# A hybrid decoder layer on eight cores: warm-up products, row factors in pieces, the head of attention and the output queues

## Chip, cores and metric

The kernel runs on all 8 cores of one Trainium2 chip. Each core computes 128 of the 1,024 tokens by itself; nothing is exchanged between cores. The metric is the device time of one execution in microseconds, which is that of the slowest core. Cores 0 to 3 are one die, cores 4 to 7 the other.

## What is computed

One decoder layer, in f32. Inputs are x (1024 x 1024), an embedding p (1024 x 256), positions and the weights:

```python
h = rms_norm(x, g_pre_mix);  z = h @ w_in          # q, k, v, gate | c_q, c_kv, k_pe
# retention: 8 heads of 64, rotary q and k, decay per head, then group norm per head
y_ret = silu(g_r) * group_norm(retention(q_r, k_r, v_r)) * g_ret_gn
# MLA: low-rank q and kv, rotary part of 32, causal softmax
y_mla = causal_attention(q_m, k_m, v_m)
x = x + rms_norm(concat(y_ret, y_mla) @ w_o, g_post_mix)
u = causal_depthwise_conv(rms_norm(x, g_pre_ffn) @ w_up, conv_w, conv_b)
f = (gelu(gate) * up) @ w_down
x = x + rms_norm(f, g_post_ffn)
e = (p @ w_ple) * sigmoid(x @ w_ple_gate + b_ple_gate)
out = x + rms_norm(e, g_post_ple)
```

## The kernel before

Five programs are written by hand, one for each of SP (all loads), POOL, ACT, DVE and PE; they meet only through semaphores, and each engine works through its own program in order. Every core sees its own 128 tokens as the last of a window of 1,024 slots.

**Start.** The slots' keys, values and latents are products of x with three column blocks of w_in. Both factors are split into a high part (fp32r, by ACT) and the rest (by POOL or DVE), and each product is three passes (PASSES). The first two slot tiles go together through k = 0 to 7 while w_in is still coming (first_tiles, L1452); the others follow one at a time (slots, L1473). slots(2) waits until ACT and DVE have read tile 0. Ahead of them, keep_warm(WARM_UP) puts 12 products of ones (24 passes) on PE (L1541). The semaphore x_first_hi counts ACT's copies of x for the first two tiles.

**Attention.** For each of 8 heads and the halo, PE makes the scores (score(n), L1665), DVE their negated maximum (top(n), L1251), ACT the exponential with its sum (softmax(n), L875), DVE the reciprocal (invert(n)), POOL the scaling; PE turns the probabilities (turn_probs, L1691), ACT and DVE copy them in two parts, and PE sums the latents for pairs of heads (attend). The retention group's work is slotted between: score_slots(pair) on PE (L1601) needs the padded queries (q_pad, L1210) for pair 0, and for the others that DVE has masked the pair before (mask_sT). Dictionaries named retention (PE, L1724), early and late (DVE, L1269) say at which head n each step stands. score(n) waits for the exponential of head n - 2, whose banks it takes. ACT's last function before the first Exp is Silu (L851).

**FFN.** All weights but w_kvl are units of 512 KB, which SP loads in order into a ring of 10 (unit, L553); unit u is issued once PE has finished unit u - 10. FF_ORDER has the gate and the up unit of tile j and then the down unit of tile j - 3, for 22 tiles. ACT and DVE split the down units and the eight units of w_ple_gate into two parts (part_hi, part_lo; MOVING lists them). The row factors g_post_ffn, b_ple_gate and g_post_ple go to all 128 partitions by one DMA (1,536 KB) before unit U_PGATE + 4 (L617). POOL, DVE and PE wait for it (L705, L1377, L1858 on).

**End.** ACT sums the squares of the FFN output (L990), DVE multiplies it by the first factor (L1388) and makes total_row (L1380), POOL the power -0.5 (L703), DVE x2 (L1393). PE turns x2 and multiplies it by w_ple_gate (gate, L1856); then come sigmoid, product, norm, and four column blocks of the output (L1428), each stored by SP (L621).

Of the kernel before, what the change touches and what calls it, by code (L numbers as in the profile page):

```python
# [19 lines left out]
P = 128  # L20
# [5 lines left out]
HEADS = 8  # L26
HEAD_DIM = 64
# [9 lines left out]

WARM_UP = 12
X1_WAIT = 4
F_WAIT = 4  # L40

# [6 lines left out]
PAIRS = HEADS // 2  # L48
FF_TILES = D_FF // P
HALO = 2  # L50
OWN_TOKENS = SEQ // CORES
OWN = HALO + OWN_TOKENS
# [4 lines left out]
QUARTERS = KD // 2  # L57
# [20 lines left out]
ALU = mybir.AluOpType  # L78
ACT = mybir.ActivationFunctionType
# [12 lines left out]
U_FF = U_PLE + KE  # L92
# [9 lines left out]


MOVING = [U_FF + FF_ORDER.index(("down", _j)) for _j in range(FF_TILES)] + [U_PGATE + _k for _k in range(KD)]
PARTS = 7
# [419 lines left out]
def column_block(ap, i):  # L525

    return ap[:, i * COLS:(i + 1) * COLS]
# [12 lines left out]
def halves(ap):  # L540

    return ap[:, 0:2 * OWN].rearrange("p (z n) -> p z n", z=2)
# [7 lines left out]
def sync_program(sp, m):  # L550
# [62 lines left out]
    for u in range(RING, UNITS):  # L613
        if u == U_PGATE + 4:

            sp.wait_ge(s.mix_sum, 1)
            sp.dma_start(m.row_gains, io.row_gains.partition_broadcast(P)).then_inc(s.row_gains_in, 16)  # L617
        unit(u)
    for i in range(QUARTERS):
        sp.wait_ge(s.out_ready, i + 1)  # L620
        sp.dma_start(column_block(io.out, i), column_block(m.out, i)).then_inc(s.out_stored, 16)  # L621
# [3 lines left out]
def pool_program(pool, m):  # L625
# [78 lines left out]

    pool.wait_ge(s.row_gains_in, 16)  # L705
    rstd_row(0, s.f_rstd)
# [7 lines left out]
def scalar_program(act, m):  # L714
# [134 lines left out]
    for half, u in enumerate((U_GATE, U_GATE_2)):  # L849
        act.wait_ge(s.unit_done, u + 2)  # L850
        act.activation(m.silu[:, 2 * half:2 * half + 2, :], halves(ps[:, 3 + half, :]), ACT.Silu).then_inc(s.silu_done, 1)  # L851

    def copy_o(half):
# [151 lines left out]
    def square_e(i):  # L1005
        act.wait_ge(s.e_ready, i + 1)
        act.activation(column_block(m.f_gained, i), column_block(m.e, i), ACT.Square, scale=D_MODEL ** -0.5, accum_out=m.sum_e[:, i:i + 1]).then_inc(s.e_sq, 1)

    sigmoid(0)
    for i in range(1, QUARTERS):  # L1010
        sigmoid(i)
        square_e(i - 1)
    square_e(QUARTERS - 1)


def vector_program(dve, m):
# [150 lines left out]
    def mask_sT(pair):  # L1167

        dve.wait_ge(s.sT_done, pair + 1)
        before = m.consts[:, K_BEFORE:K_BEFORE + 2 * OWN].rearrange("p (t n) -> p t n", t=2)  # L1170
        for z in range(2):
            dve.tensor_tensor(m.s_T[:, pair, :, z * OWN:(z + 1) * OWN], halves(ps[:, SCORE_BANKS[z], :]), before, ALU.mult).then_inc(s.sT_ready, 1)
# [32 lines left out]
    own(dve.tensor_tensor(m.q_cos, m.q_cos, m.q_sin, ALU.add))  # L1205
    dve.wait_ge(s.pads, 3)
    inner = m.consts[:, K_INNER:K_INNER + PAIRS * OWN].rearrange("p (r n) -> p r n", r=PAIRS)
    for z in range(2):
        rows = slice(z * HEAD_DIM, (z + 1) * HEAD_DIM)
        dve.tensor_tensor(m.q_pad[rows, :, z, :], m.q_cos[rows], inner[rows], ALU.mult).then_inc(s.q_ready, 1)  # L1210

# [51 lines left out]
    def copy_probs(n):  # L1263
        for c in range(2):
# [3 lines left out]

    early = {1: [lambda: mask_sT(0)], 2: [lambda: mask_sT(1)], 3: [lambda: mask_sT(3)],  # L1269
             6: [lambda: centre_o(0), lambda: centre_o(1)], 7: [lambda: variance(1)]}  # L1270
    late = {2: [gather_halo, lambda: mask_sT(2)],
            7: [refine_o, lambda: gate_o(0)], 8: [lambda: gate_o(1)]}
    for n in range(HEADS + 2):
        if 1 <= n <= HEADS + 1:
            invert(n - 1)
        if n == HEADS - 1:
            variance(0)
        if n <= HEADS:
            top(n)
        for step in early.get(n, []):  # L1280
            step()
        if 0 <= n - 2 < HEADS:
            copy_probs(n - 2)
        for step in late.get(n, []):
            step()
# [49 lines left out]
    def part_lo(i):  # L1335
        dve.wait_ge(s.part_hi, i + 1)
        dve.tensor_tensor(m.parts[1][i % PARTS], m.ring[:, MOVING[i] % RING, :], m.parts[0][i % PARTS].bitcast(F32),  # L1337
                          ALU.subtract).then_inc(s.part_lo, 1)
# [27 lines left out]
    for j in range(FF_TILES):  # L1366
# [5 lines left out]
        if j == FF_TILES - 2:  # L1372
            part_lo(j)
    part_lo(FF_TILES)


    dve.wait_ge(s.row_gains_in, 16)  # L1377

# [3 lines left out]
    for c in range(2):  # L1382
        if c == 1:
            part_lo(FF_TILES + 1)
        dve.wait_ge(s.f_sq, c + 1)
        if c == 1:
            add_total(0, m.sum_f[:, 1:2], m.sum_f[:, 0:1])
        dve.tensor_tensor(column_half(m.f_gained, c), ps[:, 4 + c, :], column_half(m.row_gains[:, 0, :], c), ALU.mult).then_inc(s.f_gained, 1)  # L1388
# [43 lines left out]
def tensor_program(pe, m):  # L1432
# [102 lines left out]
    def keep_warm(count):  # L1535

        for _ in range(count):
            pe.matmul(ps[:, 7, 0:P], m.ones, m.ones, start=True, stop=True)

    pe.wait_ge(s.filled, 1)  # L1540
    keep_warm(WARM_UP)  # L1541
    first_tiles()
    for t in range(2, TILES):
# [173 lines left out]
    def attend_halo():  # L1717
        pe.wait_ge(s.pT_halo, 2)
        pe.wait_ge(s.av_copied, PAIRS)
        for t in range(TILES):  # L1720
            last = pe.matmul(ps[:, 6, 0:HEADS * HALO], m.lat[:, t, :], m.halo_T[:, t, :], start=(t == 0), stop=(t == TILES - 1))
        last.then_inc(s.av_done, 1)

    retention = {1: [lambda: score_slots(0)], 2: [lambda: score_slots(1), lambda: score_slots(2)], 3: [lambda: score_slots(3)],  # L1724
                 4: [lambda: (retain(0), retain(1))], 5: [lambda: (retain(2), retain(3))],
# [139 lines left out]

    keep_warm(F_WAIT)
    pe.wait_ge(s.row_gains_in, 16)
    add_bias(2)
# [135 lines left out]
```

## Time and profile before

| | us |
|---|---|
| timed runs | 382.25 and 403.1, median 392.67 |
| the profiled execution's own time | 382.74 |
| its span on the slowest core (core 2) | 381.0 |
| spans of the other cores | 372.3 to 379.4 |
| PE busy | 363.0 (95%) |
| DVE / ACT / POOL busy | 216.5 / 157.5 / 68.3 |

The page shows the slowest core. PE, DVE, ACT and POOL are the four computing engines; PEld is the weight load of PE, SP the engine that issues loads. Busy time of PE is modelled, since products are pipelined. The granted clock is the share of full speed that PE's clock was given. The chain of work that ended last is followed back from the last instruction, at each step to what released it.

### The profile page before, as it was taken

Reading aid. Unit: us, or ns where it says so; the run is one execution under the profiler, and the core shown is the slowest. Engines: PE = TensorE matmul, PEld = TensorE weight load, DVE = VectorE, ACT = ScalarE, POOL = GpSimd, SP = SyncE. Lnnn points to the kernel's source line nnn. Section 1 sums busy time; section 2 is a strip of 40 time slices with the busy share of each in tenths; the row PEclk is TensorE's granted clock in tenths of the full one; section 3 lists DMA queues with packets and bytes.
Section 4 is the critical chain, followed back from the end, with each engine's and each line's share of the span. In section 5 each row is a group of like instructions: output and inputs, shape, how many; then the busy total and the mean of one; then the engine's idle time right before and its main releaser. Section 6 shows DMA issues by size and latency. Waiting matters only on the chain.

```text
span 381.0 us, 7412 instructions; the slowest of 8 cores (372.3 to 381.0 us)
## 1 busy us (share of the span) xinstructions
PE 363.0 (95%) x2422; PEld 333.8 (88%) x2422; DVE 216.5 (57%) x471; ACT 157.5 (41%) x325; POOL 68.3 (18%) x105
## 2 busy tenths in 40 slices
PE   5999999999999999699999999999999999999692
PEld 5899999999999999578799979999999999998492
DVE  0798873563321437564680364875565565666574
ACT  3665531351211326544551245544334243356353
POOL 2323772550531700221220000000000000000002
PEclk9699999999999989999999989888888888888798
DMA  6996997302001777100000899888879788779601
GB/s 161 323 331 198 285 321 275 110 13 99 2 0 41 235 246 221 48 2 0 3 3 0 224 308 343 255 280 263 278 268 265 270 278 276 255 255 249 248 1 55
DMA packets 19909, 69.44 MB, mean 182 GB/s; under 512 B 2208, under 2 KB 3616, under 8 KB 19744
## 3 DMA queue, kind: packets, MB, share of 16 engines
q1 hardware_dynamic: 19584, 68.36, 56.5%
q10 hardware_dynamic: 288, 0.61, 0.7%
q8 instruction: 20, 0.33, 0.4%
q14 instruction: 17, 0.14, 0.1%
HBM read 68.44 MB, written 0.52 MB: 181 GB/s over the span
## 4 chain that ended last, share of the span: by engine, by line
PE 86%; DMA 5%; DVE 3%; issue 2%; ACT 2%; DVEq 0%; POOLq 0%; ACTq 0%; POOL 0%; SPq 0%
PE banks L1449 28%; PE banks L1532 27%; PE banks L1824 7%; PE banks L1731 4%; DMA row_gains<-in_row_gains 3%; PE banks L1713 3%; PE banks L1857 3%; PE banks L1698 2%; PE banks L1688 2%; DMA w_raw<-in_w_kvl 2%; PE banks L1802 1%; DVE neg_top L1255 1%; PE banks L1506 1%; PE banks L1590 1%; ACT probs L881 1%
## 5 line engine op out<-in xcount | busy, mean ns | idle before, releaser
L1532 PEld LDWEIGHTS banks<-h_own,unit_ring 128*128 128x128 f32 x864 | 116.2, 216 | 1.8
L1532 PE MATMUL banks<-h_own,unit_ring 128*128 128x130 f32 x864 | 117.0, 301 | 0.0
L1449 PE MATMUL banks<-w_kvl,x_part 128*128 128x336 f32 (+1 forms) x504 | 95.5, 351 | 3.0 <-ACT w_kvl L721 3.0
L1449 PEld LDWEIGHTS banks<-w_kvl,x_part 128*128 128x128 f32 x504 | 85.8, 194 | 11.4 <-issue 3.5
L1824 PE MATMUL banks<-part,ffn_inner 128*128 128x512 f32 x88 | 30.9, 447 | 0.0
L1346 DVE SCALAR_TENSOR_TENSOR conv_acc<-up_normed,gains,conv_acc 128x128 f32<-128x128 f32 x88 | 25.1, 345 | 1.4 <-ACT conv_acc L967 1.4
L703 POOL TENSOR_TENSOR rstd_row<-total_row,neghalf 128x1 f32<-128x1 f32 x2 | 1.1, 553 | 135.1 <-DVE total_row L1380 135.1
L1082 DVE SCALAR_TENSOR_TENSOR rope_products<-banks,rstd_x,rope_cos 128x512 f32<-128x512 f32 x8 | 6.0, 751 | 33.2 <-PE banks L1449 32.8
L958 ACT ACTIVATE part<-unit_ring 128x1024 fp32r<-128x1024 f32 x18 | 18.6, 1050 | 13.9 <-DMA unit_ring<-in_units 11.1
L967 ACT ACTIVATE conv_acc<-up_normed,gains 128x128 f32<-128x128 f32 x44 | 19.3, 485 | 11.1 <-DVE up_normed L1333 10.6
L752 ACT ACTIVATE lat_raw<-banks,rstd_x 128x160 f32<-128x160 f32 x8 | 3.2, 396 | 49.9 <-PE banks L1449 49.9
L1333 DVE TENSOR_TENSOR up_normed<-banks,norm_own 128x260 f32<-128x260 f32 x22 | 9.4, 428 | 22.7 <-PE banks L1532 22.6
L1023 DVE SCALAR_TENSOR_TENSOR w_kvl<-w_raw,w_kvl 128x592 fp32r<-128x592 f32 x16 | 14.6, 924 | 11.6 <-ACT w_kvl L721 11.6
L1824 PEld LDWEIGHTS banks<-part,ffn_inner 128*128 128x128 f32 x88 | 18.5, 219 | 2.6
L694 POOL TENSOR_SCALAR probs<-probs,inverse 128x1024 f32<-128x1024 f32 (+1 forms) x9 | 10.1, 1124 | 57.7 <-DVE inverse L1261 57.7
L958 ACT ACTIVATE part_rows<-unit_ring 128x1024 fp32r<-128x1024 f32 x12 | 12.5, 1054 | 15.1 <-DMA unit_ring<-in_units 12.2
L1824 PE MATMUL banks<-part_rows,ffn_inner 128*128 128x512 f32 x44 | 17.9, 449 | 0.0
L974 ACT ACTIVATE gelu<-conv_acc 128x128 f32<-128x128 f32 x22 | 6.8, 310 | 25.8 <-DVE conv_acc L1346 25.7
L1337 DVE TENSOR_TENSOR part<-unit_ring,part 128x1024 fp32r<-128x1024 f32 x13 | 15.8, 1218 | 0.8 <-ACT part L958 0.7
L1337 DVE TENSOR_TENSOR part<-unit_ring,part_rows 128x1024 fp32r<-128x1024 f32 x12 | 14.6, 1220 | 2.9 <-ACT part_rows L958 2.7
L1731 PE MATMUL banks<-mix,unit_ring 128*128 128x130 f32 x128 | 15.8, 281 | 0.0
L1267 DVE TENSOR_TENSOR probs_T<-banks,probs_T 128x512 fp32r<-128x512 f32 x16 | 10.3, 685 | 9.3 <-ACT probs_T L892 9.3
(228 smaller groups left out, 563.5 us busy)
## 6 DMA issues: line engine op xcount, KB each, us to landing
unit_ring<-in_units SPq DMA_DIRECT2D x98, 512.0 KB, 5.2
w_raw<-in_w_kvl SPq DMA_DIRECT2D x7, 596.0 KB, 12.3
x_row<-in_x_rows SPq DMA_DIRECT2D x8, 512.0 KB, 8.1
x_raw<-in_x_turned SPq DMA_DIRECT2D x6, 512.0 KB, 6.4
row_gains<-in_row_gains SPq DMA_DIRECT2D x1, 1536.0 KB, 12.9
mask_raw<-in_masks SPq DMA_DIRECT2D x1, 640.0 KB, 4.3
consts<-in_consts SPq DMA_DIRECT2D x1, 582.0 KB, 10.7
x_own<-in_x_own SPq DMA_DIRECT2D x1, 520.0 KB, 9.7
```

The lines of the kernel that those rows point to most:

```text
L958: act.activation(m.parts[0][i % PARTS], m.ring[:, u % RING, :], ACT.Copy).then_inc(s.part_hi, 1)
L967: act.activation(m.acc[:, j % 2, i, :], m.up[:, j % 2, i, HALO:OWN], ACT.Identity, scale=m.gains[:, C_TAP2 + c:C_TAP2 + c + 1], bias=m.gai ...
L1023: dve.scalar_tensor_tensor(m.w[1][:, k, cols], m.w_raw[:, k, cols], m.w_in[:, k, 0:1], m.w[0][:, k, cols].bitcast(F32), ALU.mult, ALU.subt ...
L1267: dve.tensor_tensor(m.prob_T[1][:, tiles, n % 2, :], src, m.prob_T[0][:, tiles, n % 2, :].bitcast(F32), ALU.subtract).then_inc(s.pT_lo, 1)
L1337: dve.tensor_tensor(m.parts[1][i % PARTS], m.ring[:, MOVING[i] % RING, :], m.parts[0][i % PARTS].bitcast(F32), ALU.subtract).then_inc(s.pa ...
L1346: return dve.scalar_tensor_tensor(acc, z[:, i, HALO - back:OWN - back], m.gains[:, tap + c:tap + c + 1], acc, ALU.mult, ALU.add)
L1449: last = pe.matmul(out, m.x[xi][t][:, k, :], m.w[wi][:, k, a:b], start=(k == 0 and xi + wi == 0), stop=(k == KD - 1 and (xi, wi) == end))
L1532: last = pe.matmul(out, w[:, k, :], acts[:, k, :], start=(k == 0), stop=(k == KD - 1))
L1713: last = pe.matmul(ps[:, 6, 0:2 * P], m.lat_parts[a][:, t, :], m.prob_T[b][:, t, :, :], start=(t == 0 and a + b == 0), stop=(t == TILES - ...
L1731: return pe.matmul(ps[:, MIX_BANKS[b // 2], (b % 2) * OWN:(b % 2 + 1) * OWN], w[:, k * P:(k + 1) * P], m.mix[:, k, :], start=(k == 0 and b ...
L1824: last = pe.matmul(ps[:, 4 + c, :], m.f[a][:, j % F_SLOTS, :], column_half(m.parts[b][j % PARTS], c), start=(j == 0 and a + b == 0), stop= ...
L1857: return pe.matmul(ps[:, 4 + q, 0:COLS], m.x2_T[a][:, k, :], column_block(m.parts[b][(FF_TILES + k) % PARTS], q), start=False, stop=(k == ...
```

## The change

- After the 12 warm-up products PE waits for ACT's first two copies of x and makes 5 more (WARM_MORE).
- The row factors are loaded one by one (512 KB each) before units U_FF + 21, U_FF + 33 and U_FF + 45 (the gate units of tiles 8, 12 and 16). The semaphore then counts to 48. The host stacks them as 3 x 1024.
- F_WAIT, the warm-up products between the FFN and the gate stage, goes from 4 to 2. DVE's part_lo(FF_TILES + 1) stands before the wait for the row factors and no longer between the two halves of the FFN output.
- ACT makes a one-element Exp after the second Silu.
- DVE pads the queries after the first maximum (early at n = 0) and takes the maximum of head 1 before the reciprocal of head 0. mask_sT(2) moves from late at n = 2 to early at n = 3, mask_sT(3) from early to late at n = 3; on PE score_slots(2) moves from n = 2 to n = 3.
- SP stores output blocks 0 and 2, ACT blocks 1 and 3.

```diff
+WARM_MORE = 5
-F_WAIT = 4
+F_WAIT = 2
+ROW_GAINS_AT = tuple(U_FF + 3 * _n for _n in (7, 11, 15))
...
     for u in range(RING, UNITS):
-        if u == U_PGATE + 4:
+        if u in ROW_GAINS_AT:
+            g = ROW_GAINS_AT.index(u)
             sp.wait_ge(s.mix_sum, 1)
-            sp.dma_start(m.row_gains, io.row_gains.partition_broadcast(P)).then_inc(s.row_gains_in, 16)
+            sp.dma_start(m.row_gains[:, g, :], io.row_gains[g].partition_broadcast(P)).then_inc(s.row_gains_in, 16)
         unit(u)
-    for i in range(QUARTERS):
+    for i in range(0, QUARTERS, 2):
         sp.wait_ge(s.out_ready, i + 1)
...
-    pool.wait_ge(s.row_gains_in, 16)
+    pool.wait_ge(s.row_gains_in, 48)
...
         act.activation(m.silu[:, 2 * half:2 * half + 2, :], halves(ps[:, 3 + half, :]), ACT.Silu).then_inc(s.silu_done, 1)
+    own(act.activation(m.lat_junk[:, 0:1], m.ones[:, 0:1], ACT.Exp))
...
     square_e(QUARTERS - 1)
+    for i in range(1, QUARTERS, 2):
+        act.wait_ge(s.out_ready, i + 1)
+        act.dma_start(column_block(m.io.out, i), column_block(m.out, i)).then_inc(s.out_stored, 16)
...
-    early = {1: [lambda: mask_sT(0)], 2: [lambda: mask_sT(1)], 3: [lambda: mask_sT(3)],
+    early = {0: [pad_queries], 1: [lambda: mask_sT(0)], 2: [lambda: mask_sT(1)], 3: [lambda: mask_sT(2)],
              6: [lambda: centre_o(0), lambda: centre_o(1)], 7: [lambda: variance(1)]}
-    late = {2: [gather_halo, lambda: mask_sT(2)],
+    late = {2: [gather_halo], 3: [lambda: mask_sT(3)],
             7: [refine_o, lambda: gate_o(0)], 8: [lambda: gate_o(1)]}
     for n in range(HEADS + 2):
+        if n == 1:
+            top(n)
         if 1 <= n <= HEADS + 1:
             invert(n - 1)
...
-        if n <= HEADS:
+        if n <= HEADS and n != 1:
             top(n)
...
     part_lo(FF_TILES)
-    dve.wait_ge(s.row_gains_in, 16)
+    part_lo(FF_TILES + 1)
+    dve.wait_ge(s.row_gains_in, 48)
...
     for c in range(2):
-        if c == 1:
-            part_lo(FF_TILES + 1)
         dve.wait_ge(s.f_sq, c + 1)
...
     keep_warm(WARM_UP)
+    pe.wait_ge(s.x_first_hi, 2)
+    keep_warm(WARM_MORE)
     first_tiles()
...
-    retention = {1: [lambda: score_slots(0)], 2: [lambda: score_slots(1), lambda: score_slots(2)], 3: [lambda: score_slots(3)],
+    retention = {1: [lambda: score_slots(0)], 2: [lambda: score_slots(1)], 3: [lambda: score_slots(2), lambda: score_slots(3)],
...
     keep_warm(F_WAIT)
-    pe.wait_ge(s.row_gains_in, 16)
+    pe.wait_ge(s.row_gains_in, 48)
```

## Rows read from the trace of the kernel before

**Rows 1.** Spans and mean granted clock of the cores

```profile
core 0: 379.4 us, clock 0.917
...
core 2: 381.0 us, clock 0.903
```

**Rows 2.** The chain that ended last, core 2: start us, us, what

```profile
342.46 12.88 DMA row_gains<-in_row_gains
```

**Rows 3.** Timeline of core 2, end of the FFN to the end: start, us, engine, line

```profile
350.27 1.22 DVE L1337 TENSOR_TENSOR part<-unit_ring,part 128x1024 fp32r<-128x1024 f32 x1
...
353.14 0.19 ACT L990 ACTIVATION_READ_ACCUMULATOR ple_sigmoid<-banks 128x1 f32 x1
...
357.24 0.21 DVE L1380 TENSOR_SCALAR total_row<-sum_f 128x1 f32<-128x1 f32 x1
...
376.96 1.67 DVE L1428 SCALAR_TENSOR_TENSOR out_rows<-ple_gained,rstd_row,x 128x256 f32<-128x256 f32 x4 [0.86 <-POOL rstd_row L703]
377.51 1.81 SPq L621 DMA_DIRECT2D out<-out_rows  x4
```

**Rows 4.** Timeline of core 2 at attention's head (in brackets: idle before, and releaser)

```profile
150.86 1.42 DVE L1210 TENSOR_TENSOR q_pad<-q_cos,consts 64x520 f32<-64x520 f32 x2 [0.53 <-DVE q_cos L1205]
...
152.32 1.23 DVE L1255 TENSOR_REDUCE neg_top<-banks 128x1 f32<-128x1024 f32 x1
...
153.62 1.28 ACT L881 ACT_TABLE_LOAD   x1 [3.40 <-DVE neg_top L1255]
...
156.26 0.47 PE L1682 MATMUL banks<-pe_T,qp_rows 128*128 128x512 f32 x1 [1.95 <-ACT probs L881]
```

**Rows 5.** Stretches of core 2: from:to, us, engines' busy time, PEclk, DMA share, GB/s

```profile
9.00:15.00 6.00, 5.86 (x17) 5.05 (x18) 3.70 (x5) 4.10 (x6) 2.56 (x3) 0.50 0.96 307
...
357.00:363.80 6.80, 5.17 (x23) 4.59 (x23) 5.74 (x11) 3.19 (x5) 0.56 (x1) 0.51 0.40 164
```

**Rows 6.** Timeline of core 2 at the start and before slots(2)

```profile
1.42 4.73 PE L1538 MATMUL banks<-ones 128*128 128x128 f32 x24 [1.42 <-POOL ones L628]
...
7.97 0.42 ACT L727 ACTIVATE x_part<-x_second 128x256 fp32r<-128x256 f32 x1 [0.87 <-DMA x_second<-in_x_turned]
...
9.14 13.14 PE L1449 MATMUL banks<-w_kvl,x_part 128*128 128x512 f32 x55 [3.00 <-ACT w_kvl L721]
...
35.12 0.29 ACT L798 ACTIVATE identR<-consts 128x128 fp32r<-128x128 f32 x1
...
36.46 0.40 ACT L752 ACTIVATE lat_raw<-banks,rstd_x 128x160 f32<-128x160 f32 x1 [1.04 <-PE banks L1449]
```

**Rows 7.** Timeline of core 0 at slots(2) and from the FFN's end

```profile
37.92 0.78 PE L1449 MATMUL banks<-w_kvl,x_third 128*128 128x512 f32 x3 [0.65 <-ACT v_rows L758]
...
353.18 0.20 ACT L990 ACTIVATION_READ_ACCUMULATOR ple_sigmoid<-banks 128x1 f32 x1
...
356.83 0.21 DVE L1380 TENSOR_SCALAR total_row<-sum_f 128x1 f32<-128x1 f32 x1
...
375.27 1.67 DVE L1428 SCALAR_TENSOR_TENSOR out_rows<-ple_gained,rstd_row,x 128x256 f32<-128x256 f32 x4 [0.87 <-POOL rstd_row L703]
```

**Rows 8.** Stretches of core 0, columns as in rows 5

```profile
156.00:159.00 3.00, 3.00 (x10) 1.90 (x8) 1.57 (x4) 1.21 (x2) 1.40 (x2) 0.50 0.00 0
...
357.00:363.80 6.80, 5.26 (x42) 5.04 (x43) 5.33 (x10) 4.43 (x6) 0.56 (x1) 1.00 0.31 124
```

**Rows 9.** The page's DMA issues: count, KB each, median us to landing

```profile
unit_ring<-in_units SPq DMA_DIRECT2D x98, 512.0 KB, 5.2
...
row_gains<-in_row_gains SPq DMA_DIRECT2D x1, 1536.0 KB, 12.9
```

**Rows 10.** The chain that ended last on core 4, in the FFN

```profile
320.02 3.58 PE banks L1532 x32
...
324.98 4.28 PE banks L1532 x32
329.26 1.57 PE banks L1824 x6
```

**Rows 11.** Waits on core 2, 225 to 352 us: us in all, times, longest

```profile
ACT part_rows L958 <- DMA unit_ring<-in_units: 12.2, 6, 3.0
```

**Rows 12.** The page's granted clock in 40 equal slices, in tenths

```profile
PEclk9699999999999989999999989888888888888798
```

More of the change, by code:

```diff
@@ L1205, in vector_program, with pad_queries @@
     own(dve.tensor_tensor(m.q_cos, m.q_cos, m.q_sin, ALU.add))
[L1206 to L1210, printed above, removed]
+    def pad_queries():
+        dve.wait_ge(s.pads, 3)
+        inner = m.consts[:, K_INNER:K_INNER + PAIRS * OWN].rearrange("p (r n) -> p r n", r=PAIRS)
+        for z in range(2):
+            rows = slice(z * HEAD_DIM, (z + 1) * HEAD_DIM)
+            dve.tensor_tensor(m.q_pad[rows, :, z, :], m.q_cos[rows], inner[rows], ALU.mult).then_inc(s.q_ready, 1)
     def gather_halo():
@@ L1985 @@
               "w_kvl": np.concatenate([pre_mix, kvl.reshape(KD, P, KVL)], axis=2), "units": np.ascontiguousarray(weight_units(a))}
-    shared["row_gains"] = np.concatenate([a[n] for n in ("g_post_ffn", "b_ple_gate", "g_post_ple")])
+    shared["row_gains"] = np.stack([a[n][0] for n in ("g_post_ffn", "b_ple_gate", "g_post_ple")])
     cores = [core_inputs(a, core, shared) for core in range(CORES)]
```

## Prediction

> **What bounds the kernel now.** I read the spans of all cores first, since the time is that of the slowest. Core 2 has 381.0 us and core 0 379.4, both on one die [rows 1]; the run took 382.74, so 1.7 lies outside the slowest core's span. Of the two timed runs the lower, 382.25, is a neighbour of the profiled one; the other, 403.1, is 20.9 higher, and no row of this profile holds such a stretch. Their median of 392.67 stands for neither. My sum is made against 382.74, and so is the forecast.
>
> Next I read the chain of work that ended last on core 2. It is PE for 86% of the span, so a change that frees another engine only counts where PE is seen to stand. It stands in three places. The first is the end of the FFN: the chain holds the one DMA of the row factors for 12.88 us [rows 2], while the rows around it show what was ready earlier [rows 3]. The second is the head of attention, where the product for head 2 has 1.95 us of idle time before it [rows 4]. The third is the start: 3.00 us without a product, and then half the granted clock [rows 5, 6]. Elsewhere PE is busy in every slice, and only its clock differs.
>
> **Row factors in three pieces (the main term).** Today line 617 stands just before unit U_PGATE+4, is issued at 342.46 and lands about 355.35. The sums of squares of the FFN output are ready at 353.33, the end of the second accumulator read [rows 3]. In the new order DVE has nothing else left in front: part_lo(FF_TILES) ends at 351.49, and part_lo(FF_TILES+1), now ahead of the wait, costs 1.22 and ends at 352.71. The first product with the factors (0.69) fits before 353.40. So total_row moves from 357.24 to about 353.4: **3.8 us** on core 2. On core 0 the same two rows are 353.18 and 356.83, so 353.18 + 0.07 = 353.25 against 356.83: 3.6, of which I take 3.4 for small hand-overs [rows 7]. PE meanwhile has two warm-up products and two bias products; the two warm-up products dropped (F_WAIT) cost nothing, as the turn of x2 waits for DVE either way.
>
> Behind that there is a second gain on core 2 alone. After its stall PE ran with a granted clock of 0.51 from 357.0 to 363.8; core 0 had 1.00 in the same stretch [rows 5, 8]. From total_row to the first output row is 357.24 to 376.96 = 19.72 us on core 2 and 356.83 to 375.27 = 18.44 on core 0 [rows 3, 7]. If the fall to the lower level (1.2 GHz) followed the stall, as I believe, it goes with it: **1.3 us** on core 2 (bounds 0 and 1.3). No other stage takes it back: the gate's last four units were issued after the row factors and come earlier now.
>
> What the pieces cost where they go: 1024 KB more makes a landing 12.9 instead of 5.2 us, so 512 KB are about 3.9 us of queue [rows 9]. Units behind a piece land up to 3.9 later. PE uses three units in 5.85 us (1.57 + 4.28, [rows 10] for the second), 1.95 each; nine units ahead is 17.6 us, less 5.2 for landing leaves 12.4 us of cover. ACT, which copies the down weights, already waits for a unit up to 3.0 us at a time, and PE shows no wait in the FFN, because down runs three tiles behind it [rows 11]. So three times 3.9, well apart, lie beside PE: zero, with 11.6 as the other end. The new waits for 48 instead of 16 in POOL, DVE and PE hold nothing queued behind them once the last piece, issued some ten units before tile 16, has landed.
>
> **Attention's head.** On core 2 the first maximum (DVE L1255) starts at 152.32, behind the two padded query products begun at 150.86 (1.42 together). PE has the scores about 151.8. The maximum then ends at 153.1 rather than 153.55. ACT loads a table for 1.28 us at 153.62, after the maximum [rows 4]; the added one-element Exp puts that load behind the Silu, where ACT is idle. Exp of head 0 thus begins near 153.15 instead of 154.91, and its sum is there 1.76 us earlier. But the queries are now padded after the first maximum, until 154.55, and score_slots(0) waits for them; it takes 0.65, so the scores of head 2 start at 155.25 instead of 156.26. Following PE on by the same durations (scores 2.2, slots 0.65, turn 1.07): score(3) starts at 159.1, slots(2) at 161.35, turn(1) ends at 163.05. There slots(3) waits for mask_sT(2), which on DVE is behind the low copies of head 0 and the maximum of head 3 and ends about 164.3. score(4) starts at 164.95, against 165.85: **0.9 us**. From there PE is busy without a gap to 208, so this is what arrives. Bounds: 0 (slots(3) waits 0.9 longer) and 1.9 (the whole of the PE idle time removed).
> Core 0 has one thing more: its clock was 0.50 from 156 to 159 behind the same idle time [rows 8]. Three microseconds at half clock cost up to 1.5; some 0.6 of it fell into waits that PE had anyway before slots(2) and slots(3). With PE silent for 0.9 instead of 1.95 us I take that dip away too: **0.9 us** on core 0 (bounds 0 and 1.5).
>
> **Five more warm-up products.** Twelve products are 24 passes in 4.73 us, 0.197 each, so five (10 passes) cost 2.0 us. They start when ACT's second copy of x ends, 8.39 on core 2, and end about 10.4; the first true product stood at 9.14 [rows 6]. So the first product comes 1.2 later, against a stretch of 6.4 us at half clock [rows 5], which costs 3.2. PE could gain 2.0 then, but it can't keep it: sine, cosine and identR end on ACT at 35.41, and the copy of the first tile's latents started at 36.46, so 1.0 is all that core 2 can win. On core 0 slots(2) waited 0.65 for ACT [rows 7], so nothing is won there and up to 0.6 can be lost unseen. Whether the clock stays up with 2.3 us of silence instead of 3.0 isn't shown by a row. Bounds on core 2: 1.0 won, 1.2 lost; I take **0.5** won.
>
> **Outputs from two queues.** SP's four issues span 1.81 us, 0.45 each, and each starting as the one before it ends; DVE makes a piece every 0.42. With ACT taking two, the last issue starts some 0.2 earlier [rows 3]. **0.2 us**, bounds 0 and 0.4.
>
> **Sum.** Core 2: 381.05 - 3.8 - 1.3 - 0.9 - 0.5 - 0.2 = 374.35. Core 0: 379.4 - 3.4 - 0.9 - 0.9 - 0.2 = 374.0. The slowest core plus 1.7 outside gives 376.0 us, 1.8% under 382.74. Of the terms only the slower of the two cores counts, so one term missed on one core costs its whole size, one won on one core nothing.
>
> **Rivals.**
> (a) The clock limit reaches into the gate stage. In the FFN the granted clock is 8 tenths [rows 12], and a tile's gate and up products take 4.28 us, where core 4 has them in 3.58 at times [rows 10], a factor of 1.19. If all cores go from the FFN straight into the gate without their 2 to 4 us of rest, and the clock stays there, the 96 gate products (some 12 us) take 2.3 longer: 378.3. The peak-current limiter of the Trainium skill (TensorE: Matmul & The Clock Gate, Part 1) is such a rule: three cores of a die with dense products put the whole die at 13/16, for as long as the load lasts. Against it, the clock line of the page has 9 in the equally dense stretch of the x products (slices 3 to 13) and falls to 8 for one slice at 133 us and in the FFN [rows 12]. Chance 0.12.
> (b) Only the row factors pay. If the head keeps its idle time (slots(3) waits longer, the clock of core 0 dips again), core 0 is at 379.4 - 3.4 - 0.2 = 375.8: 377.5. For it: two new hand-overs between PE and DVE at slots(0) and slots(3). Against: the table load is plainly on the path today. Chance 0.14.
> (c) Everything at its better bound: core 2 gets 1.0 at the start and 1.9 in the head, core 0 the 1.9 and 0.9, with 0.3 at the outputs: core 0 at 379.4 - 3.6 - 1.9 - 0.9 - 0.3 = 372.7: 374.4. Chance 0.17.
> (d) Slower than before: the three pieces come in front of down units on which ACT already waits, and the delay passes ACT, DVE and the gelu to PE. At full price 3 x 3.9 = 11.6, and 376.0 + 11.6 = 387.6. It decides once PE stands more than 6.7 / 3 = 2.2 us per piece, for which a unit would have to be over 14 us late. Chance 0.04.
>
> **Numbers.** The forecast has 0.53, with its own range of 374.5 to 378. The range to hold 8 in 10 reaches down below (c) and up past (a) and (b), with room for one dip of the clock in a place where none was: 373.5 to 380.5; (d) is outside. A measurement of this kernel tells about 2% from no change, which is 375.1 here: (c) and about a third of the forecast's share lie below, 0.34. Slower by over 2% needs (d) with a still dearer piece: 0.03. The rest, 0.63, is within 2%.
>
> **What would show it.** Right: no row-factor DMA in the chain; total_row within 0.2 us behind the second accumulator read on every core; FFN groups of 5.85 us with no PE idle time; the Exp table load before the first maximum; scores of head 4 about 0.9 earlier, measured from the first scores; granted clock 1.00 on cores 0 and 2 through the gate. Wrong at the start: slots(2) on core 2 later than 38.1, or the clock at 0.50 after 9 us though the five products ran. Wrong in the FFN: an idle time of PE ended by a unit's DMA. Wrong at the end: a clock of about 0.8 in the stretch behind the FFN on most cores. A dip on one core that the other runs don't have would move the result by 1 to 1.5 us with none of this being false.

## The result and the profile after

The changed kernel took 376.43 us in the median, the kernel before 382.75 beside it on the same chip. The ratio is 0.9852 with a 95% interval of 0.9829 to 0.9876: 1.5% faster, within the 2% that count as the same here. The forecast was 376.0. The ratio leaves out three slow executions, 403.1 and 403.36 us before and 395.12 after.

The profiled execution took 376.1 us. The spans of die 0:

```profile
core 0: 371.8 us, clock 0.923
core 1: 373.3 us, clock 0.925
core 2: 373.9 us, clock 0.918
core 3: 374.6 us, clock 0.916
```

The two cores of the forecast [rows 1] lost 7.1 and 7.6 us. The slowest is now core 3, which had 375.5 before and was in no line of my sum. The timeline of core 2 from the end of the FFN, against [rows 3]:

```profile
350.95 0.19 ACT L994 ACTIVATION_READ_ACCUMULATOR ple_sigmoid<-banks 128x1 f32 x1
351.25 0.21 DVE L1392 TENSOR_SCALAR total_row<-sum_f 128x1 f32<-128x1 f32 x1
...
369.85 1.67 DVE L1438 SCALAR_TENSOR_TENSOR out_rows<-ple_gained,rstd_row,x 128x256 f32<-128x256 f32 x4 [0.87 <-POOL rstd_row L706]
370.41 1.13 SPq L624 DMA_DIRECT2D out<-out_rows  x2
370.81 1.14 ACTq L1020 DMA_DIRECT2D out<-out_rows  x2
```

total_row starts 0.11 us behind the end of the second read; it was 3.91. The head of attention on the same core, against [rows 4]:

```profile
148.90 1.28 ACT L855 ACT_TABLE_LOAD   x1
...
152.15 1.11 ACT L885 ACTIVATE probs<-banks,neg_top 128x1024 f32<-128x1024 f32 x1 [1.75 <-DVE neg_top L1264]
...
153.53 0.72 PE L1622 MATMUL banks<-q_pad,k_T 64*128 64x130 f32 x8 [1.20 <-DVE q_pad L1219]
...
163.00 0.72 PE L1622 MATMUL banks<-q_pad,k_T 64*128 64x130 f32 x8 [1.27 <-DVE s_T L1179]
```

The table load left the path. Before, PE stood three times in core 2's head, 3.26 us in all: 1.95 for ACT [rows 4] and 0.96 and 0.35 for DVE:

```profile
161.09 0.72 PE L1610 MATMUL banks<-q_pad,k_T 64*128 64x130 f32 x8 [0.96 <-DVE s_T L1172]
...
164.35 0.72 PE L1610 MATMUL banks<-q_pad,k_T 64*128 64x130 f32 x8 [0.35 <-DVE s_T L1172]
```

Now it stands twice, both times for DVE and 2.47 us in all: 1.20 before the slots of pair 0 and 1.27 before those of pair 3. Three stretches of core 2 (columns as in [rows 5]):

```profile
9.00:15.00 6.00, 6.00 (x35) 5.50 (x34) 3.83 (x5) 3.18 (x4) 2.31 (x2) 1.00 0.98 316
240.00:335.00 95.00, 95.00 (x620) 90.74 (x619) 60.15 (x158) 37.95 (x71) 0.00 (x0) 0.81 0.93 287
352.00:360.00 8.00, 7.50 (x58) 6.84 (x58) 5.87 (x11) 5.76 (x10) 0.17 (x1) 0.94 0.00 0
```

The FFN's stretch in the kernel before, same core:

```profile
240.00:335.00 95.00, 95.00 (x619) 90.71 (x618) 59.61 (x157) 37.98 (x70) 0.00 (x0) 0.81 0.84 271
```

PE is busy for all 95 us in both, at a granted clock of 0.81; the pieces show only as a DMA share of 0.93 instead of 0.84. The DMA issues of the page and the waits for units on core 2, against [rows 9] and [rows 11]:

```profile
unit_ring<-in_units SPq DMA_DIRECT2D x98, 512.0 KB, 6.1
row_gains<-in_row_gains SPq DMA_DIRECT2D x3, 512.0 KB, 9.1
```

```profile
ACT part_rows L962 <- DMA unit_ring<-in_units: 16.1, 6, 5.3
ACT part L962 <- DMA unit_ring<-in_units: 13.7, 8, 4.9
```

To see where the time went I cut each core's span at six rows of its timeline: the start of slots(2), the first product of score(0), the start of the halo's maximum, the end of the second accumulator read, total_row and the first output row. The stages sum to the span, within 0.02 us. The stage from total_row to the first output row is called the gate below.

| stage, us | mean of 8 cores: before, after | core 2 | core 3 |
|---|---|---|---|
| to slots(2) | 36.85, 36.91 | 38.08, 36.34 | 36.11, 37.16 |
| to score(0) | 111.97, 111.98 | 111.42, 111.81 | 111.41, 111.82 |
| attention's head and heads | 44.09, 43.51 | 44.33, 43.50 | 43.97, 43.51 |
| to the second read (holds the FFN) | 156.91, 157.12 | 159.50, 159.50 | 159.07, 159.69 |
| to total_row | 3.11, 0.11 | 3.91, 0.11 | 2.47, 0.11 |
| to the first output row | 18.87, 18.51 | 19.72, 18.60 | 18.43, 18.45 |
| to the end | 4.08, 3.92 | 4.09, 4.00 | 4.07, 3.81 |

In the mean the cores lost 3.8 us, of which 3.0 is the wait for the row factors. The slowest core lost 6.4, because the old slowest, core 2, had a late start, a long wait and a dip in the gate at once, and the new one has none.

### The profile page after: what moved, and what is told of

Same layout as the page of the kernel before. It is cut to its first block, busy times and chain, and to the rows that moved or that the text cites. A ratio compares the mean times of both kernels' runs of the same rounds, so it can differ in the third digit from the quotient of the medians.

```text
span 374.6 us, 7431 instructions; the slowest of 8 cores (369.9 to 374.6 us)
## 1 busy us (share of the span) xinstructions
PE 360.4 (96%) x2428; PEld 331.0 (88%) x2428; DVE 216.0 (58%) x471; ACT 156.8 (42%) x326; POOL 68.3 (18%) x105
## 4 chain that ended last, share of the span: by engine, by line
PE 83%; issue 5%; DVE 5%; DMA 3%; ACT 2%; SPq 1%; DVEq 0%; POOLq 0%; POOL 0%; ACTq 0%
PE banks L1542 30%; PE banks L1459 21%; PE banks L1836 9%; PE banks L1743 4%; PE banks L1725 3%; PE banks L1700 3%; DMA w_raw<-in_w_kvl 3%; PE banks L1710 2%; PE banks L1814 1%; PE banks L1694 1%; PE banks L1516 1%; PE banks L1602 1%; PE banks L1622 1%; DVE part L1348 1%; DVE rope_cos L1067 1%
## 5 line engine op out<-in xcount | busy, mean ns | idle before, releaser
L1459 PE MATMUL banks<-w_kvl,x_part 128*128 128x336 f32 (+1 forms) x504 | 93.5, 345 | 0.7 <-DVE w_kvl L1030 0.6
L1459 PEld LDWEIGHTS banks<-w_kvl,x_part 128*128 128x128 f32 x504 | 83.4, 189 | 9.4 <-issue 1.6
L1836 PEld LDWEIGHTS banks<-part,ffn_inner 128*128 128x128 f32 x88 | 18.5, 219 | 2.6
L1276 DVE TENSOR_TENSOR probs_T<-banks,probs_T 128x512 fp32r<-128x512 f32 x16 | 10.3, 683 | 8.8 <-ACT probs_T L896 8.8
L1743 PEld LDWEIGHTS banks<-mix,unit_ring 128*128 128x128 f32 x128 | 15.0, 194 | 0.2 <-issue 0.2
## 6 DMA issues: line engine op xcount, KB each, us to landing
x_own<-in_x_own SPq DMA_DIRECT2D x1, 520.0 KB, 10.3
```

The source lines that it names most:

```text
L1276: dve.tensor_tensor(m.prob_T[1][:, tiles, n % 2, :], src, m.prob_T[0][:, tiles, n % 2, :].bitcast(F32), ALU.subtract).then_inc(s.pT_lo, 1)
L1459: last = pe.matmul(out, m.x[xi][t][:, k, :], m.w[wi][:, k, a:b], start=(k == 0 and xi + wi == 0), stop=(k == KD - 1 and (xi, wi) == end))
L1743: return pe.matmul(ps[:, MIX_BANKS[b // 2], (b % 2) * OWN:(b % 2 + 1) * OWN], w[:, k * P:(k + 1) * P], m.mix[:, k, :], start=(k == 0 and b ...
L1836: last = pe.matmul(ps[:, 4 + c, :], m.f[a][:, j % F_SLOTS, :], column_half(m.parts[b][j % PARTS], c), start=(j == 0 and a + b == 0), stop= ...
```

## The experiments

They ran in three rounds, each on another chip (10, 7 and 8 in the record, which doesn't number the chip of the result). There the kernel before took 363.6, 363.8 and 364.6 us, not 382.75. Most of the difference stands in the rows: these rounds' kernels ran the FFN at a granted clock of 1.00 (0.98 and more over 240 to 335 us), where the result's round had 0.81 on die 0 and 0.85 to 0.87 on die 1. Whether the chip or something else about the round sets this is open; "the chip of the result" below stands for that round. The clock of the FFN turned out to decide the case. "FFN stage" below is the stage to the second read, as the mean of eight cores; "gap" is the stage to total_row.

**The row factors alone** (before, with all that the change does to them):

```diff
-        if u == U_PGATE + 4:
+        if u in ROW_GAINS_AT:
...
+    part_lo(FF_TILES + 1)
     dve.wait_ge(s.row_gains_in, 48)
```

> The kernel before with the row factors in three pieces alone (F_WAIT 2 and the moved part_lo with it). My theory: the row factors are the main term. total_row follows the second accumulator read within 0.2 us on every core (before: 1.2 to 4.5), the first output row comes 18.4 to 18.6 behind total_row on all cores (before up to 19.7), PE has no idle time in the FFN, and the slowest core is 3.4 to 5 us shorter than in the kernel before: ratio 0.986 to 0.991. Rival, everything at work elsewhere: the gain of the whole change comes from the head and the start as much as from here, and this gives under 2 us, ratio over 0.995. Rival, the clock limit of the FFN reaches into the gate: 20.5 us from total_row to the first output row, and a ratio of 0.995.

Measured: 368.04 us against 363.56, ratio 1.0109 (1.0067 to 1.0151): slower by more than the interval, though within 2%. The gap fell to 0.10 us on one core and 0.67 to 0.69 on the others (0.2 had been expected everywhere), and the gate took 18.4 us on every core. But the FFN stage took 150.76 us, where the next kernel, with the single load, has 142.07. My main term was refuted on this chip in its hidden cost, not in its gain.

**Attention's part alone**: the Exp, pad_queries and the moved top, masks and slots on the kernel before.

> The kernel before with attention's part alone: the one-element Exp behind the second Silu, padded queries after the first maximum, the moved masks and slots. My theory: from the first product of score(0) to the maximum of the halo 43.5 us on every core (before 43.8 to 45.2), so 0.3 to 0.8 on most cores, and 1.7 on a core that had the dip to half clock at 156 us; ratio 0.996 to 0.999. Rival (rigid head): slots(3) waits for its mask as long as score(2) waited before, the stretch stays at 43.8 and the ratio at 1.000.

Measured: 362.57 us, ratio 0.9971 (0.9946 to 0.9996); the head took 43.50 to 43.53 us on all cores, as expected.

**The change without the five products:**

```diff
-    pe.wait_ge(s.x_first_hi, 2)
-    keep_warm(WARM_MORE)
```

> The changed kernel without the five more warm-up products and their wait. If they pay: the granted clock falls to 0.50 at 9 to 15 us on most cores again, slots(2) starts 0.5 later in the mean of the cores, and the ratio to the kernel before is about 0.987, 0.001 to 0.002 above that of the whole change. If the start is bound by the chain of ACT, DVE and the loads, the dip returns but slots(2) starts at 36.9 in the mean as in both kernels, and the ratio is 0.985 as with the whole change.

Measured: 366.39 us, ratio 1.0076 (1.0048 to 1.0104). slots(2) starts at 37.50 in the mean, against 36.98 in the next kernel, which has the five products; four cores had a lowered clock at the start. Alone that would say that they pay; more kernels say otherwise, as shown further down. Neither number of mine for the ratio could hold, as the pieces cost 8 us in the FFN here (150.22 against 142.07 to 142.54 without them).

**The change without the pieces** (F_WAIT and part_lo go back with them):

```diff
-        if u in ROW_GAINS_AT:
+        if u == U_PGATE + 4:
```

> The changed kernel with the row factors in one load before U_PGATE + 4 again (F_WAIT 4 and part_lo between the halves with it); the start, the head and the outputs stay as changed. My theory: total_row waits again 2 to 5 us behind the second accumulator read, and the whole gain but about 1.5 us goes: ratio 0.994 to 0.998. The wait can even be longer than before, since the FFN ends earlier against a load that is issued with the ring. Rival: the other parts carry half of the gain, ratio 0.990 to 0.993.

Measured: 361.69 us, ratio 0.9945 (0.9922 to 0.9967). Gap 3.75, FFN stage 142.54. So at full clock the rest of the change gains 0.55%, and the pieces give it back and more.

**The whole change on a chip with full clock, and PE held back by hand.** Two products more per gate and up unit, overwritten by the unit's own:

```diff
         w = take(u).rearrange("p (k c) -> p k c", k=KD)
+        if U_FF <= u and not blocks:
+            for _ in range(2):
+                pe.matmul(out, w[:, 0, :], acts[:, 0, :], start=True, stop=True)
```

> The changed kernel once more, unchanged, beside the kernel before on the same chip. The pieces alone made the kernel slower (1.011) where the FFN ran at a granted clock of 1.00, and the changed kernel was faster (0.985) where it ran at 0.81. Theory (cover by clock): the sign of the change goes with the FFN's clock. At 1.00 PE needs a unit every 1.65 us, the loads bring one no faster, so each piece moves the end of the FFN 3 us back: ratio 1.005 to 1.010, PE idle in the FFN 4 to 8 us. At 0.81 (1.95 us a unit): ratio 0.985, no idle time. Rival: the slower result of the pieces alone comes from the old head and start that stood around them, and the whole change is faster on this chip too, 0.985 to 0.995.

> The kernel before with PE held back in the FFN by hand: each gate and up unit (but the first) gets two more products of its first k block in front of its own, which are overwritten; at full clock that is about 0.94 us more per tile, 5.9 us for three units as at the clock of 0.81. Alone it says nothing; it is the base for the next run. If PE sets the pace of the FFN at full clock, it is 17 to 20 us slower than the kernel before; if the loads do, under 12.

> The same two products per unit on the kernel with the row factors in three pieces alone. Theory (cover by clock): with 5.9 us per three units on PE the pieces are hidden again, at any granted clock: PE has no idle time ended by a unit in the FFN, total_row comes within 0.7 us of the second accumulator read, and this kernel is 2.5 to 4.5 us faster than the padded kernel before, though without the padding it is 4 us slower. Rival (the pieces cost by themselves: a broadcast stops the queue whatever PE does): it stays 3 to 5 us slower than the padded kernel before.

Measured on one chip:

| kernel | us | ratio to before | FFN stage | gap |
|---|---|---|---|---|
| the change | 367.37 | 1.0120 (1.0072 to 1.0168) | 151.21 | 0.58 |
| before, padded | 382.34 | 1.0509 (1.0468 to 1.0550) | 159.94 | 4.55 |
| pieces alone, padded | 376.05 | 1.0347 (1.0313 to 1.0381) | 159.94 | 0.54 |

The changed kernel, whose ratio was 0.985, is slower here, by 1.2%. The padding costs 18.5 us (382.34 against 363.84), inside the 17 to 20 foretold for an FFN whose pace PE sets, and brings the kernel before to the time that it had on the chip of the result. Without padding the pieces alone cost 4.5 us; with it they gain 6.3 (382.34 - 376.05). PE in the FFN of the changed kernel, core 0:

```profile
294.43 3.74 PE L1542 MATMUL banks<-h_own,unit_ring 128*128 128x130 f32 x32
...
299.40 3.74 PE L1542 MATMUL banks<-h_own,unit_ring 128*128 128x130 f32 x32
304.63 0.47 PE L1836 MATMUL banks<-part_rows,ffn_inner 128*128 128x512 f32 x1 [1.49 <-DVE part L1348]
...
331.83 0.47 PE L1836 MATMUL banks<-part_rows,ffn_inner 128*128 128x512 f32 x1 [0.74 <-DVE part L1348]
...
335.41 0.47 PE L1836 MATMUL banks<-part_rows,ffn_inner 128*128 128x512 f32 x1 [1.95 <-DVE part L1348]
```

and the waits of the same core there:

```profile
ACT part_rows L962 <- DMA unit_ring<-in_units: 15.3, 6, 5.0
DVE part L1348 <- ACT part_rows L962: 13.9, 7, 4.6
...
PE banks L1836 <- DVE part L1348: 6.3, 4, 2.1
```

Three units take 4.97 us (294.43 to 299.40), 1.66 each, where the clock of 0.81 made it 1.95. A down unit that lands late holds ACT, then DVE, then PE. Over the whole FFN stage PE stood 7.1 to 8.2 us on each core. The pieces show how the delay adds up. On core 0 the three landed 8.3, 7.9 and 8.0 us after their issue on the chip of the result, and 11.0, 14.5 and 17.5 us here; with PE padded (pieces alone) it was 8.6, 8.0 and 7.9. The page's median here:

```profile
row_gains<-in_row_gains SPq DMA_DIRECT2D x3, 512.0 KB, 14.7
```

The waits bring a second loss, of the clock. Core 0 had it at the end of the FFN, a granted clock of 0.77 in the mean of 15 us:

```profile
330.00:345.00 15.00, 11.19 (x39) 7.89 (x37) 12.82 (x28) 9.82 (x17) 0.56 (x1) 0.77 0.60 191
```

In the four kernels with pieces at full clock and no padding, 17 of 32 cores spent 3.3 to 9.7 us of the FFN stage at 0.50; in all others no core did. In the changed kernel that is 3.3 us in the mean of the cores, so at most half of it, 1.6, of the 8.7 us by which the stage is longer than without pieces. Now the same 95 us of core 4, first in the padded kernel before, then in the padded pieces:

```profile
240.00:335.00 95.00, 95.00 (x749) 90.83 (x749) 58.77 (x154) 37.46 (x68) 0.00 (x0) 1.00 0.90 268
351.00:360.00 9.00, 6.07 (x23) 4.79 (x24) 6.48 (x12) 2.47 (x5) 0.56 (x1) 0.63 0.68 224
```

```profile
240.00:335.00 95.00, 95.00 (x748) 90.79 (x747) 57.46 (x152) 36.64 (x68) 0.00 (x0) 1.00 0.97 287
351.00:360.00 9.00, 7.95 (x60) 6.97 (x59) 7.02 (x13) 6.43 (x10) 0.56 (x1) 1.00 0.11 43
```

With PE as slow as at 0.81, but the clock at 1.00, PE is never idle in the FFN stage of any core, and the pieces are free. The rival, that a broadcast costs by itself whatever PE does, is refuted. The gain is larger than I expected because the slowest core of the padded kernel before had the longest gap (5.84) and a dip behind it (19.73 us to the first output row, 18.43 in the other kernel).

**The copies laid out in DRAM, one load** (the diff is against the change without the pieces):

```diff
-            sp.dma_start(m.row_gains, io.row_gains.partition_broadcast(P)).then_inc(s.row_gains_in, 16)
+            sp.dma_start(m.row_gains, io.row_gains).then_inc(s.row_gains_in, 16)
...
-    shared["row_gains"] = np.concatenate([a[n] for n in ("g_post_ffn", "b_ple_gate", "g_post_ple")])
+    shared["row_gains"] = np.repeat(np.stack([a[n][0] for n in ("g_post_ffn", "b_ple_gate", "g_post_ple")])[None], P, axis=0)
```

> The changed kernel with the row factors in one load before U_PGATE + 4 again, and their 128 copies laid out in DRAM, so that the load reads 1,536 KB of different addresses instead of the same 12 KB 128 times. If the repeated reading makes the load dear (512 KB of it took 3.9 us of queue, a unit of the same size 1.64), total_row comes 0 to 2 us behind the second accumulator read instead of 3 to 5, and the kernel is 2 to 4 us faster than the one with the single broadcast load (0.9945 at full clock), ratio 0.985 to 0.990. If only bytes and the order in the queue count, nothing changes: 0.994.

Measured: 360.14 us, ratio 0.9897 (0.9861 to 0.9934); gap 1.79 instead of 3.75. The issue row with the broadcast, and with the copies:

```profile
row_gains<-in_row_gains SPq DMA_DIRECT2D x1, 1536.0 KB, 13.3
```

```profile
row_gains<-in_row_gains SPq DMA_DIRECT2D x1, 1536.0 KB, 10.9
```

The intervals of the two ratios overlap (from 0.9922 to 0.9934), so the gap decides, not the time: 2 us shorter.

**The copies, in three pieces** (the change, reading io.row_gains[g] without a broadcast):

> The changed kernel with the three pieces where they are, but read from 128 copies in DRAM. If the price of a piece among the FFN's units is the repeated reading of one row, a piece costs what a unit costs, 1.64 us, and the FFN ends 3 times 1.64 less what was idle, some 4 us later than without pieces (fsq about 337 instead of 341): ratio near 1.000 at full clock. If it is the bytes alone, fsq stays at 341 and the ratio at 1.012.

Measured: 362.55 us, ratio 0.9951 (0.9933 to 0.9969), FFN stage 146.38. Against 142.54 without pieces a broadcast piece costs (151.21 - 142.54) / 3 = 2.9 us, one of copies 1.3. Of the 8.7 us that the pieces cost at full clock, 4.8 went with the repeated reading and 3.8 stay with copies. Each share holds what PE lost at half clock (2.2 us at 0.50 in the mean of the cores here, 3.3 with the broadcast), and each kernel is one profiled execution on a chip of its own; without pieces the stage was 142.0 to 143.0 us on all three. Ratio 1.000 had been expected; it did better.

**One function alone:** only the added Exp on the kernel before.

> The kernel before with the one-element Exp behind the second Silu and nothing else. The exponential of head 0 then starts about 1.3 us earlier against the first product of score(0), since the table (1.28 us) is there. If that reaches the end of the head, the stretch from score(0) to the halo's maximum is 43.3 to 43.8 us and the dip to half clock at 152 to 157 us is gone, so the reordering in the whole change added nothing. If the order mattered too, it stays near 43.8 (with dips 44.2 to 45.2), since the padded queries and the low copies keep DVE and PE where they were.

Measured in one profiled execution of 362.07 us: the head took 43.03 to 43.11 us. Its idle times of PE on core 1:

```profile
152.47 0.47 PE L1683 MATMUL banks<-pe_T,qp_rows 128*128 128x512 f32 x1 [0.66 <-ACT probs L882]
157.30 0.72 PE L1611 MATMUL banks<-q_pad,k_T 64*128 64x130 f32 x8 [0.94 <-DVE s_T L1173]
160.56 0.72 PE L1611 MATMUL banks<-q_pad,k_T 64*128 64x130 f32 x8 [0.37 <-DVE s_T L1173]
```

1.97 us in all, against 1.20 + 1.27 = 2.47 in the changed kernel. With the old order and no dip it is 44.31 (a core of the pieces alone). So at full clock the Exp is worth 1.2 us, and the reordering costs 0.4 of it; I had expected 43.3 at best. No core had the dip behind 152 us. On the chip of the result a core without a dip had 43.81 to 43.97 before, except core 2, so there the whole head could give less; the Exp alone was not run there.

**A longer warm-up in the wait** (before):

```diff
-F_WAIT = 4
+F_WAIT = 24
```

> The kernel before with F_WAIT 24 instead of 4: PE makes products of ones through the whole wait for the row factors. Theory: the fall to half clock at the start of the gate follows PE's idle time, so it is gone on all eight cores, and total_row to the first output row is 18.4 to 18.6 us everywhere, where the kernel before has 19.2 to 19.7 on some cores; 24 products take 3.1 us at full clock, no longer than the wait, and cost nothing. Rival: the dip comes from the heavy FFN before it and stays on three to five cores.

Measured in one profiled execution of 362.43 us. No core fell to half clock at the start of the gate. Core 4:

```profile
331.20 5.52 PE L1538 MATMUL banks<-ones 128*128 128x128 f32 x48
336.55 1.46 PE L1864 MATMUL banks<-row_gains,consts 128*128 128x256 f32 x6
```

But the products took 5.5 us and not 3.1: each is two passes, 0.115 a pass. They outlast the wait on the cores with a short one (gap 2.19 on this core) and delay the turn of x2, so the gate stage is 18.46 to 20.15 us. The dip does follow PE's silence. Filling it with this many products saves nothing: the mean from total_row to the output is 19.08 us, against 18.85 in the run before this one.

**A version from what was learnt:** the changed kernel with the wide load before U_PGATE + 2 in place of the pieces, and mask_sT(2) moved from early at n = 3 to

```diff
+        if n == 3:
+            mask_sT(2)
         if n <= HEADS and n != 1:
             top(n)
```

> Two changes to the kernel with one wide load. First, the load stands before U_PGATE + 2, two units earlier, with F_WAIT 2 and part_lo(FF_TILES + 1) ahead of DVE's wait as in the changed kernel. Second, in attention mask_sT(2) comes before the maximum of head 3, on which slots(3) waited 1.27 us. Theory: no load is put among the FFN's units, so the FFN ends where it ends without the pieces (fsq 331 to 333 at full clock); the load comes 3.3 us earlier than in the kernel with it before U_PGATE + 4, and total_row follows the second accumulator read within 0.7 us (there 1.1 to 2.3). The head shortens from 43.5 to about 42.7 us. Ratio 0.980 to 0.985 at full clock, about 0.98 at 0.81. Rivals: the last gate units come too late behind 1,536 KB and PE waits for them in the gate (total_row to the first output row over 19.5 us, ratio 0.99); or the mask only delays the maximum of head 3 by its own 0.8 us and the head stays at 43.5.

Measured: 358.36 us against 364.56, ratio 0.9836 (0.9813 to 0.9859). Gap 0.24, FFN stage 142.99, the gate 18.43 on every core, and a head of 42.54 to 42.58. That is 0.5 us less than with the Exp alone, so the reordering does pay once mask_sT(2) stands ahead of the maximum. One idle time over 0.2 us is left in the head (core 1):

```profile
151.99 0.72 PE L1622 MATMUL banks<-q_pad,k_T 64*128 64x130 f32 x8 [1.20 <-DVE q_pad L1217]
```

It beats the kernel before and, by its ratio on another chip, the changed kernel (1.0120) at full clock. At 0.81 it was not run; that it wins there too is only argued, from a load that stands in nobody's way.

## Why the prediction was right, and where it was not

The forecast of 376.0 met 376.43, on the chip whose profile it was made from. Its steps:

- **Row factors, 3.8 and 3.4 us.** Measured 3.80 on core 2 and 3.35 on core 0; total_row stood 0.11 us behind the second read on every core.
- **Clock dip behind the stall, 1.3 on core 2.** Measured 1.12 (19.72 to 18.60). In the seven kernels with a gap under 0.8 us in the mean, no core of 56 took over 19.1 us from total_row to the output; in the six where PE stood idle (the one with 24 warm-up products aside), 19 of 48 did. No row tells which cores.
- **Pieces hidden in the FFN, cost zero.** True at 0.81 (the stage is 0.2 us longer in the mean, PE busy throughout; 0.6 on core 3), and reasoned badly. "Nine units ahead is 17.6 us, less 5.2 for landing" is a stock, and three calls on a stock need it filled again in between. That is a question of rates: at 0.81 PE takes 1.95 us a unit, and a unit of 0.524 MB at 320 GB/s (the rate of the kernels with one wide load) is 1.64, so the 12 units between two pieces win back 12 x 0.31 = 3.7 us, more than the 2.9 that a piece cost. At 1.00 they win back 12 x 0.02 = 0.2. The trace before could have said so: its DMA share in the FFN was 0.84 at 1.95 us a unit, which at 1.66 would be 0.84 x 1.95 / 1.66 = 0.99. Rival (d), with 0.04, was this mechanism; its point of decision, a unit over 14 us late, was wrong. At full clock it came true, at 367.37 us against 361.69 without the pieces (on two of the three chips).
- **Attention's head, 0.9 on both cores, and 0.9 for the dip on core 0.** Core 2 gained 0.83, core 0 1.70 with its dip, but the other six 0.30 to 0.46. Both waits for DVE were in my sum. What it missed is that I had read the head on core 2: it and core 0 stood 1.95 and 1.94 us for the exponential, the other six 1.45 to 1.61, while after the change all eight heads take 43.49 to 43.52. Nor had I seen that the moves lose 0.4 of what the Exp gives at full clock.
- **Five products, 0.5 won on core 2.** Core 2 started slots(2) 1.74 earlier, past my bound of 1.0, core 3 1.05 later, the mean is unchanged (36.85, 36.91). Core 2's gain is not the products' alone: ACT's second copy of x ended at 7.00 and not at 8.39 [rows 6], as its load came sooner. The ten passes took 1.35 us and not 2.0:

```profile
6.58 0.42 ACT L730 ACTIVATE x_part<-x_second 128x256 fp32r<-128x256 f32 x1 [0.94 <-DMA x_second<-in_x_turned]
...
7.15 1.35 PE L1548 MATMUL banks<-ones 128*128 128x128 f32 x10 [0.47 <-ACT x_part L730]
```

  Over all runs the six kernels with the five products start slots(2) at 37.38 in the mean, with a lowered clock on 17 of 48 cores, the eight without at 37.24, with 42 of 64. The dip gets rarer and nothing comes of it. Cores without a dip start it at 37.01 with the products and at 36.57 without, cores with one at 38.07 and 37.59. So the dips go with a later start by 1.0, and the products themselves with one by some 0.5; the two weigh each other up. Much of it is the loads: a straight line through the cores, with the dip as a term of its own, gives a start 0.6 us later for a copy of x that ends 1 us later. On core 3 slots(2) waited for ACT both before and after:

```profile
36.11 1.16 PE L1449 MATMUL banks<-w_kvl,x_third 128*128 128x512 f32 x5 [0.66 <-ACT v_rows L758]
```

```profile
37.16 1.16 PE L1459 MATMUL banks<-w_kvl,x_third 128*128 128x512 f32 x5 [0.66 <-ACT v_rows L761]
```

- **Outputs, 0.2.** The last stage is 0.16 shorter in the mean, 0.09 on core 2.
- **Rival (a), the clock limit in the gate,** came only at the edge. I had expected a granted clock of 1.00 on cores 0 and 2 through the gate; core 2 had 0.94 from 352 to 360 us. The gate took 18.60 us there against 18.43 and 18.44 on the two cores that had 1.00: 0.2 more and not 2.3. The Trainium skill (TensorE: Matmul & The Clock Gate, Part 1) puts a die with dense products on three cores at 13/16 for as long as the load lasts and advises to budget 1.95 GHz for sustained dense products on all cores. The FFN of die 0 on the chip of the result agrees, with 0.81. The kept profiles of the three other chips don't: all their cores ran the same FFN at 1.00 where no piece made PE wait.

That 376.0 was so near is partly luck: I summed cores 0 and 2, which came to 371.8 and 373.9 against my 374.0 and 374.35, and the slowest was core 3 with 374.6.

## What to carry to other kernels

Whether added loads are hidden is a comparison of two rates, the engine's time per tile at the clock it is granted and the queue's, and not of how far ahead the ring runs; it should be made for the full clock as well, since another run may be granted it. Read a row that all partitions need from copies laid out in DRAM, and place its load behind the last load that the critical stage needs. Try each part of a reordering alone: here, at full clock, one added instruction made the gain and the moves around it took a third away, until one of them was placed better.

## What the hardware did that I had not expected

- The same program took 382.75 us in one round and 363.6 to 364.6 in three others, 5% apart, mostly by the granted clock of the FFN: its stage took 156.9 us in the mean at 0.81 to 0.87 and 142.0 to 143.0 at 1.00. The stage before score(0), where the clock also fell for a while [rows 12], took 112.0 against 108.6.
- With a wait of PE as short as 1.94 us in the head, the clock fell to 0.50 on core 0 [rows 8], and on four of eight cores in the pieces alone; with no wait over 1.28 us it fell in the head on no core of nine kernels.
- Reading 12 KB 128 times landed in 12.4 to 14.4 us on the eight cores, and the same 1,536 KB from different addresses in 10.3 to 11.4, in kernels that are otherwise the same.
- With all eight cores loading, the DMA engines were nearly full in the FFN at full clock (share 0.96 to 1.00), at 307 to 326 GB/s. The Trainium skill (HBM Reference, Specifications) gives about 358 GB/s as the effective rate per core; none of these stretches reached it. The kernel with one wide load, core 3:

```profile
240.00:335.00 95.00, 92.92 (x684) 86.01 (x682) 69.09 (x178) 45.97 (x85) 0.23 (x1) 1.00 1.00 318
```
